# Output weights and first FFN blocks requested earlier, h scaled on VectorE, in a decoder layer on eight cores

**Trace summary.** One profiled execution on the slowest core, in us unless ns is written; L12 is line 12 of the kernel. 1 busy time (PEld: TensorE's weight loads), 2 busy tenths in 40 slices (PEclk: granted clock), 3 DMA queues, 4 the chain that ended last, 5 costly groups with the idle time before them and its releaser, 6 DMA issues.

```text
span 1906.2 us, 40880 instructions; the slowest of 8 cores (1888.7 to 1906.2 us)
## 1 busy us (share of the span) xinstructions
PE 1495.0 (78%) x14686; PEld 1071.6 (56%) x14791; DVE 835.9 (44%) x1682; ACT 849.1 (45%) x1933; POOL 447.7 (23%) x583
## 2 busy tenths in 40 slices
PE   2777777777777773157999889984859999999997
PEld 2667666677667652135777677771324444444443
DVE  2566666666666653013444344431534444442111
ACT  1566666666666662134554445543841111112111
POOL 3222222222223213003443132232420000020222
PEclk9899999989999986577999899997979999999999
DMA  9500100000100008992443333305642221254332
GB/s 172 87 24 24 43 25 24 24 27 24 37 30 18 13 10 14 194 195 69 112 112 90 67 69 69 54 13 139 205 143 34 45 34 34 45 86 103 111 111 77
DMA packets 84965, 133.70 MB, mean 70 GB/s; under 512 B 11520, under 2 KB 54528, under 8 KB 84768
## 3 DMA queue, kind: packets, MB, share of 16 engines
q0 software_dynamic: 29232, 48.93, 16.7%
q1 hardware_dynamic: 55536, 82.15, 16.2%
HBM read 143.89 MB, written 36.10 MB: 94 GB/s over the span
## 4 chain that ended last, share of the span: by engine, by line
PE 60%; ACT 11%; DVE 9%; issue 7%; DMA 6%; SPq 5%; POOL 1%; DVEq 0%; ACTq 0%; POOLq 0%; another core or an unknown queue 0%
PE psb L2441 8%; PE psb L2427 8%; PE psb L2422 8%; PE psb L1693 8%; PE psb L1157 6%; PE psb L1707 3%; PE psb L713 2%; PE psb L658 2%; DMA wgd<-w_in 2%; PE psb L699 2%; SPq L1644 2%; PE psb L2284 2%; SPq L1632 1%; PE psb L1785 1%; ACT L848 1%
## 5 line engine op out<-in xcount | busy, mean ns | idle before, releaser
L1693 PE MATMUL psb<-sxn,wgate 128*128 128x256 bf16 x1536 | 211.0, 283 | 4.4 <-ACT mgth L1727 4.2
L2422 PE MATMUL psb<-hnT,wfi 128*128 128x512 bf16 (+1 forms) x847 | 173.0, 342 | 13.3 <-DMA wfi<-w_ffn_in 11.6
L2427 PE MATMUL psb<-hnT,wfi 128*128 128x512 bf16 (+1 forms) x880 | 175.9, 343 | 0.0
L1765 POOL TENSOR_TENSOR mgacc<-mgacc,mgterm 128x256 f32<-128x256 f32 (+1 forms) x144 | 98.0, 680 | 325.5 <-DVE mgterm L1751 316.4
L2453 ACT ACTIVATE fth<-psb 128x512 f32<-128x512 f32 (+1 forms) x110 | 57.5, 522 | 254.7 <-PE psb L2422 253.0
L1693 PEld LDWEIGHTS psb<-sxn,wgate 128*128 128x128 bf16 x1536 | 149.6, 101 | 30.7 <-issue 7.0
L2441 PE MATMUL psb<-wfo,actT 128*128 128x512 bf16 (+1 forms) x733 | 160.8, 379 | 0.8
L1727 ACT ACTIVATE mgth<-psb 128x256 f32<-128x256 f32 (+1 forms) x216 | 78.7, 365 | 154.6 <-PE psb L1693 147.5
L2478 DVE SCALAR_TENSOR_TENSOR fs<-fth,psb 128x512 f32<-128x512 f32 (+1 forms) x110 | 65.4, 594 | 169.1 <-ACT fth L2453 166.7
L1751 DVE SCALAR_TENSOR_TENSOR mgterm<-mgth,psb 128x256 f32<-128x256 f32 (+1 forms) x144 | 57.2, 397 | 185.6 <-ACT mgth L1727 140.6
L2422 PEld LDWEIGHTS psb<-hnT,wfi 128*128 128x128 bf16 x880 | 75.8, 98 | 95.4 <-issue 13.0
(11 more groups left out here) (365 smaller groups left out, 3017.6 us busy)
## 6 DMA issues: line engine op xcount, KB each, us to landing
wfi<-w_ffn_in POOLq DMA_DIRECT2D x22, 512.0 KB, 5.1
xt<-x_prompt SPq DMA_DIRECT2D x16, 512.0 KB, 4.8
oxt<-x_prompt SPq DMA_DIRECT2D x16, 512.0 KB, 4.3
h_spill<-hall SPq DMA_DIRECT2D x16, 512.0 KB, 5.2
fhx<-h_spill SPq DMA_DIRECT2D x16, 512.0 KB, 5.2
y_prompt<-fyt SPq DMA_DIRECT2D x16, 512.0 KB, 3.7
wgate<-w_gate POOLq DMA_DIRECT2D x8, 768.0 KB, 69.3
wfo<-w_ffn_out POOLq DMA_DIRECT2D x22, 256.0 KB, 20.2
```

Of the source, the lines that this page charges most:

```text
L1693: ins = h.matmul(PS[par][:, 0:W], lhsT=wg[fc][:, k, b, :], rhs=xn_of(g, k), start=(k == 0), stop=(k == 7))
L1765: h.tensor_tensor(out=acc[i % 2][:, 0:W], in0=acc[i % 2][:, 0:W], in1=term[t % 2][:, 0:W], op=ALU.add).then_inc(e.up("g_ad"), 1)
L2422: ins = h.matmul(PS[2 * par][:, 0:W], lhsT=wb[:, k, 0, :], rhs=hnT[:, k, s0:s0 + W], start=(k == 0), stop=(k == 7))
L2427: ins = h.matmul(PS[2 * par + 1][:, 0:W], lhsT=wb[:, k, 1, :], rhs=hnT[:, k, s0:s0 + W], start=(k == 0), stop=(k == 7))
```

**Starting point.**

- median of 3 runs: 1910.12 us
- lowest and highest: 1909.32 and 2073.19 us
- the profiled execution, its own time: 1907.76 us
- its span on the slowest core (core 2): 1906.2 us
- spans of the 8 cores: 1888.7 to 1906.2 us
- PE / DVE / ACT / POOL busy, share of the span: 78% / 44% / 45% / 23%
- granted TensorE clock, mean of core 2: 0.912
- output stage: first and last start of its projection matmuls: 1307.8 and 1393.8 us
- TensorE in 1400 to 1420 us: busy 4.74 of 20 us, granted clock 0.50

**Computes.**

```python
# attention of the sample tokens into cached keys and values (branch 3)
s = jnp.einsum('bthd,bmhd->bhtm', mq, mem_k) * (MEM_HD ** -0.5)
p = jax.nn.softmax(s, axis=-1)
o_mem = jnp.einsum('bhtm,bmhd->bthd', p, mem_v)

merged = g_hg * (o_hg @ w_br_hg) + g_gdn * (o_gdn @ w_br_gdn) + g_mem * (o_mem @ w_br_mem)
h = x + rmsnorm(merged @ w_out, g_post_mix)

gate, up = jnp.split(rmsnorm(h, g_pre_ffn) @ w_ffn_in, 2, axis=-1)
ff = (jax.nn.silu(gate) * up) @ w_ffn_out
y = h + rmsnorm(ff, g_post_ffn)
```

**Patch.** The output weights `wo` become two halves, `wo0` where the transposed cached keys were and `wo1` where the cached keys were, and GpSimd requests them in step 14 of merge group 7 (the last prompt group), after the last scores of the cached keys, instead of after the merge. The first two FFN blocks are requested when the output stage begins, into buffers placed for that; the third keeps its time. The scaled copy `ohs` of h is written by VectorE (a `tensor_scalar` behind the `hnT` write of its round), no longer by ScalarE.

```diff
@@ cache_pool
             if s == 13 and u < 3:
                 e.wait_ge("v_tr", 4 * u + 4)
                 load_k(u + 1)
+            if s == 14 and u == 3:
+                e.wait_ge("v_tr", 16)
+                e.wait_ge("v_s", 8)
+                for k in range(8):
+                    h.dma_start(out=wo_2[k // 4][:, k % 4, :], in_=w_out[128 * k:128 * k + 128, :]).then_inc(S["ld_wo"], 16)
@@ buffers of the output stage
-    wo = Mem(nc, OFF_ST)("wo", [128, 8, D], BF16)
+
+    wo_2 = [Mem(nc, OFF_ST + 8192)("wo0", [128, 4, D], BF16), Mem(nc, OFF_SB)("wo1", [128, 4, D], BF16)]
@@ out_pool
         merge_done(e)
+        for j in range(2):
+            h.dma_start(out=wfi[j][:, :, :, :], in_=w_ffn_in[j]).then_inc(S["ld_wfi%d" % j], 16)
         for t in range(17):
@@ out_load_pool is gone
-    def out_load_pool(e):
-        e.wait_ge("v_o", 4)
-        e.wait_ge("v_s", 8)
-        for k in range(8):
-            e.h.dma_start(out=wo[:, k, :], in_=w_out.rearrange("(k p) c -> p k c", p=128)[:, k, :]).then_inc(S["ld_wo"], 16)
@@ out_pe
-                                       rhs=wo[:, k, half * 512:(half + 1) * 512], start=(k == 0), stop=(k == 7))
+                                       rhs=wo_2[k // 4][:, k % 4, half * 512:(half + 1) * 512], start=(k == 0), stop=(k == 7))
@@ out_act
-                e.wait_ge("o_rt", t + 1)
-                e.wait_ge("o_tr", t - 1)
-                h.activation(out=ohs[t % 2][0:rows, :], in_=hall[0:rows, t, :], func=AF.Copy,
-                             scale=ostat[0:rows, 80 + t:81 + t]).then_inc(e.up("o_hs"), 1)
@@ out_dve, at the end of round r
+            if 1 <= r < 18:
+                t = r - 1
+                rows = x_tiles[t][1]
+                e.wait_ge("o_rt", t + 1)
+                e.wait_ge("o_tr", t - 1)
+                h.tensor_scalar(out=ohs[t % 2][0:rows, :], in0=hall[0:rows, t, :], scalar1=ostat[0:rows, 80 + t:81 + t],
+                                scalar2=None, op0=ALU.mult).then_inc(e.up("o_hs"), 1)
@@ buffers of the FFN
-    wfi = [sb("wfi%d" % i, [128, 8, 2, 128], BF16) for i in range(3)]
-    s2 = sb("fs2", [128, 512], F32)
+    wfi = [Mem(nc, off)("wfi%d" % i, [128, 8, 2, 128], BF16) for i, off in enumerate((166016, 190432, 170112))]
+    sb = Mem(nc, 174208)
@@ ffn_pool
-        for j in range(22):
+        for j in range(2, 22):
             e.wait_ge("f_u", 5 * (j - 2))
             h.dma_start(out=wfi[j % 3][:, :, :, :], in_=w_ffn_in[j]).then_inc(S["ld_wfi%d" % (j % 3)], 16)
```

More of the change, by code:

```diff
@@ L2368, in emit_program @@
     fyt = [sb("fyt%d" % i, [128, D], F32) for i in range(2)]
-    assert sb.off <= OFF_HNT
+    assert sb.off <= 190432
     sb = Mem(nc, SB_BASE)
@@ L2373, in emit_program @@
     fstat = sb("fstat", [128, 8], F32)
+    s2 = sb("fs2", [128, 512], F32)
     assert sb.off <= OFF_H
@@ L2542, in _ @@
             groups(e, merge_pool, nothing, hst_pool, gst_pool, nothing, cache_pool)
-            out_load_pool(e)
             out_pool(e)
```

**Estimate beforehand.** Late weights were taken to bound the output stage's two borders, and ScalarE the tiles in between. 18 - 1 + 10 + 6 = 33 us off 1910 led to a forecast of 1876 us, range 1866 to 1889.

**After the run.** Faster: a run takes 1.3% less time than it did.

The changed kernel takes 1884.93 us (median of 5 runs, lowest 1879.35) beside 1910.12 us; its ratio to the kernel before is 0.9869, interval 0.985 to 0.9888. That is 1.3% faster, some 25 us. One of the five runs of each kernel was slow, with a lower granted clock on the cores of one die (2017.47 and 2073.19 us); the ratio is taken from the others.

The account below looks back on a forecast made before the run.

Parts of the forecast that it names:

- The two borders: Entry and exit of the output stage, where TensorE waits for late weights: 18 us and 10 us to be gained.
- the term between them: Output stage tiles: without the scaling on ScalarE, 0.3 to 0.5 us less a tile over 16 tiles, 6 us.
- the 18 us forecast: Entry to the output stage: early weights let TensorE start near 1288 instead of 1307.8, less 1 to 3 us.
- The late gain vector: Output stage entry: gain vector and first x tiles, still requested then beside two FFN blocks, take back 1 to 3 us.
- the 10 us: Exit to the FFN: 9.7 us of transfer for the first block leave the chain; stores of h allow no more.
- The eight issues in the merge: Merge: the eight issues hold GpSimd's adds for over 4 us, nearly all covered by buffers and a wait: -1 us.
- The step that failed: Output stage tiles: scaling and hand-overs cost VectorE about 1.1 us, making it the limit at 4.6 to 4.8 us.
- the way to the other side: Output stage: VectorE's scaling and GpSimd's add slow each other, 7 us and more a tile, eating all 33 us: 1915 us.

**Why the prediction was right, and which part of it was not.**

I had forecast 1876 us (1866 to 1889), from a sum of 33 us (which from 1910 gives 1877): 18 at the entry to the output stage, 10 at the start of the FFN and 6 in the tiles between, less 1 for the issues in the merge. Measured were 1884.93 us, ratio 0.9869, a gain of 25 us: range and direction held. The two borders came out as forecast and slightly better; the term between them had the wrong sign, and the range held because it was wide enough for that. The stage times that follow are means over the 8 cores of one profiled execution of each kernel.

**The main cause of the gain is the early request of the output weights.** Before, TensorE stood 22.0 us for them after the merge; afterwards it waited 2.1 us there, for the last merged column. With only that request put back behind the merge, TensorE waited 23.3 us for the weights, and the kernel took 1901.67 us, ratio 0.9959. The gap between the merge's last gate matmul and the first output projection fell from 21.4 to 2.2 us, 19.2 us; of the 18 us forecast, 19.8 were for this gap, with 1 to 3 taken back for the gain vector.

**The late gain vector cost little.** VectorE did stand 6.0 us until it had landed, in the timeline of the changed kernel:

```profile
1293.90 6.85 PE L2286 MATMUL psb<-wo,mrgT 128*128 128x512 bf16 x31 [2.06 <-ACT mrgT L1715]
...
1299.76 0.16 DVE L2340 TENSOR_TENSOR ostat<-ostat 128x1 f32<-128x1 f32 x1 [6.02 <-DMA gpm<-g_post_mix]
...
1301.90 1.41 DVE L2344 SCALAR_TENSOR_TENSOR hall<-psb,ostat,gpm 128x512 f32<-128x512 f32 x2 [1.98 <-ACT ostat L2316]
```

From the first projection to the first tile multiplied by the gain vector 8.0 us passed (1293.90 to 1301.90), and 8.8 us before (1307.8 to 1316.6). Most of the 6.0 us ran beside the first tile's projection and squares, which ended at 1298.1, so the vector was 1.6 us late. Against that stands the clock: behind the short gap TensorE was granted 1.00 from 1295 to 1305 us, the 2.4 GHz level, where after standing 22 us it had been granted a mean of 0.73 from 1307 to 1317. With both loads early and the scaling left on ScalarE the output stage, from its first to its last projection, took 85.5 us against 86.1 before, so on balance the late vector and x tiles lengthened nothing there.

**The FFN blocks were worth the 10 us.** The stretch from the last projection to the first FFN matmul fell from 22.8 to 11.8 us, 11 us against my 10; about 1 us of that is the moved scaling, since without it and with both loads early the stretch took 12.8. With only these requests put back TensorE waited 11.0 us for the first block, the stretch took 22.5 us and the kernel 1890.46 us.

**The eight issues in the merge were hidden, as far as the traces can tell.** I had taken 1 us for them. The merge took 438.0 us before and 438.6 after; this mean ranges from 435.2 to 440.1 us over all the runs, so 1 us can't be read from it. Nearer to the issues (1261.3 to 1265.0 us in the changed kernel) TensorE's waits from 1235 to 1275 us, on the slowest core of each kernel, first before and then after, add up to 3.1 and 2.9 us:

```profile
PE psb L2140 <- DVE mPv L2196: 2.4, 1, 2.4
PE psb L1693 <- ACT mgth L1727: 0.4, 1, 0.4
PE psb L1707 <- DVE mgterm L1751: 0.3, 1, 0.3
```
```profile
PE psb L2145 <- DVE mPv L2201: 2.9, 1, 2.9
```

**The step that failed is the price of the scaling on VectorE.** I put it at 1.1 us, for which no row of the kernel before had such an instruction, and from it a tile at 4.6 to 4.8 us where ScalarE had needed 5.05, a gain of 6 us. It took 2.05 us in nearly every tile, a tile took 5.28 us, and the output stage grew from 86.1 to 89.2 us. One reading behind the term was loose too. ScalarE did not run through a tile without a gap: in the kernel before it was busy for 33.57 of the 40 us from 1340 to 1380, and waited 0.35 us in each tile for VectorE's sum:

```profile
1345.73 0.20 ACT L2311 ACTIVATE ostat<-ostat 128x1 f32<-128x1 f32 x1 [0.35 <-DVE ostat L2342]
```

The forecast did name the slow scaling as the way to the other side, but as a slowing of both operations that would have to reach 7 us a tile; only the scaling was slowed, and its real size was enough to turn the sign of that term, not of the sum.

The cause is GpSimd's add of x, which runs at the same time. The trace of the changed kernel shows it: the scaling ends a fixed time after the add, whenever it began. On the slowest core it began 0.84 us after the add's start and took 2.06 us; on core 2 the first scaling began 1.45 us after an add's start and took 1.44 us:

```profile
1328.55 2.35 POOL L2260 TENSOR_TENSOR hall<-hall,oxt 128x1024 f32<-128x1024 f32 x1 [2.92 <-DVE hall L2344]
...
1329.39 2.06 DVE L2360 TENSOR_SCALAR ohs<-hall,ostat 128x1024 bf16<-128x1024 f32 x1
```
```profile
1303.12 2.34 POOL L2260 TENSOR_TENSOR hall<-hall,oxt 128x1024 f32<-128x1024 f32 x1 [0.49 <-DMA oxt<-x_prompt]
1304.57 1.44 DVE L2360 TENSOR_SCALAR ohs<-hall,ostat 128x1024 bf16<-128x1024 f32 x1 [3.39 <-ACT ostat L2328]
```

1304.57 + 1.44 = 1306.01, which is 0.55 us after the add's end at 1305.46; on the slowest core it is 1331.45 against 1330.90, again 0.55. On all 8 cores each of the 128 scalings that began beside an add ended 0.54 to 0.56 us after it, and the 8 of the last tile (64 rows), which ran beside none, took 0.73 to 0.74 us. Two runs then changed one side each. With the add cut to 32 columns the same scaling took 0.74 us in every tile, a tile 4.56 us, about what the forecast had said, and the kernel 1867.09 us (ratio 0.9787). With the add whole and the scaling written as two instructions that take ones from PSUM as their second operand, they took 1.40 us together in the middle of the add, and the kernel 1874.54 us (ratio 0.9822). The add itself was never stretched: its median was 2.35 us before and after.

The Trainium skill, "SBUF — State Buffer", section "Who interferes with whom", says that GpSimd and a VectorE instruction in a 2-port mode exclude each other for a whole instruction, the one that starts second waiting, that `tensor_scalar` can enter such a mode, and that a VectorE instruction with at most one SBUF input outside these modes does not contend. The traces agree with it: 2.05 us second to the add, 0.74 us without it, no waiting with the operand in PSUM. In which mode an instruction ran no trace shows. The Trainium skill, "VectorE: DVE Perf Modes", section "Mode 2×_2P — use both read ports for one tensor", gives the other half, that f32 gets two results a cycle in it; here 1024 columns took 0.74 us in that form and 1.40 us in the other.

**The moved scaling was no gain at all.** With the scaling given back to ScalarE and both loads early the kernel took 1877.56 us (ratio 0.9834, 0.9815 to 0.9854), less than with the whole change, whose interval (0.985 to 0.9888) it just overlaps. The moved scaling alone on the kernel before gave 1908.32 us, ratio 1.001 (0.9998 to 1.0021). By the stages it costs 2 to 3 us, the tail that it shortens by about 1 us counted. So this term came out 8 to 9 us below the forecast, and the two loads with their issues about 3 us above it (29.9 us by the stages, with the scaling on ScalarE, against 27). That leaves 27 us of the 33 by the stages; the measured 25 us and their interval of 21 to 29 us fit it.

**What to carry to other kernels.**

Weights that are needed when a stage opens should be requested where their space falls dead, not where the stage begins: two such requests gave 19 and 10 us here by the stages, and their issues cost nothing that the merge showed. Before an operation is moved to VectorE, look at what GpSimd does in that stretch, not at VectorE's free share: VectorE was 44% busy over the span, and the move still lengthened each tile from 5.05 to 5.28 us. If it has to run beside GpSimd's work, the form counts more than the time it takes alone: the one of 0.74 us alone took 2.05, the one of 1.40 us stayed at 1.40.

**What the runs showed of the hardware that I had not expected.**

- A `tensor_scalar` of 128x1024 from f32 to bf16, SBUF to SBUF, takes 0.74 us without GpSimd beside it and ends 0.55 us after the end of a GpSimd add that began before it; the add (2.35 us) is not slowed.
